# Two MLPs: the norm's row factor moves behind PSUM, and the modulation sums of the projections move into the attentions

**Profile.** One profiled execution on the slowest core, in us unless ns is written; L12 is line 12 of the kernel. 1 busy time (PEld: TensorE's weight loads), 2 busy tenths in 40 slices (PEclk: granted clock), 3 DMA queues, 4 the chain that ended last, 5 costly groups with the idle time before them and its releaser, 6 DMA issues. The chain is left out here.

```text
span 3371.3 us, 47340 instructions
## 1 busy us (share of the span) xinstructions
PE 3112.6 (92%) x18304; PEld 2688.1 (80%) x18304; DVE 1759.8 (52%) x2701; ACT 1159.7 (34%) x1812; POOL 302.2 (9%) x268
## 2 busy tenths in 40 slices
PE   3999887999998899889999998999999999899997
PEld 2678775888887678768887897899999898778885
DVE  8538686554545547663333445554344345554343
ACT  3243633222222344534443332243223332243222
POOL 0000210101002000102223000010001100010001
PEclk8999898999999999789999999999999999999998
DMA  6201042333332111222222111122322211122322
GB/s 261 67 16 63 8 162 83 112 111 107 113 111 103 42 34 51 82 88 95 93 93 94 57 45 44 51 88 83 104 85 95 78 45 45 57 94 86 108 86 89
DMA packets 102380, 280.27 MB, mean 83 GB/s; under 512 B 35904, under 2 KB 36032, under 8 KB 100832
## 3 DMA queue, kind: packets, MB, share of 16 engines
q1 hardware_dynamic: 97568, 262.39, 23.2%
q0 software_dynamic: 3808, 10.38, 1.0%
q10 hardware_dynamic: 864, 5.57, 0.4%
HBM read 276.17 MB, written 2.10 MB: 83 GB/s over the span
## 5 line engine op out<-in xcount | busy, mean ns | idle before, releaser
L340 PE MATMUL ps<-h_hi,hi_ring 128*128 128x512 f32 (+1 forms) x2416 | 829.5, 343 | 91.1 <-DVE h_lo L657 62.7
L259 ACT ACTIVATE hi_ring<-ring 128x1024 fp32r<-128x1024 f32 (+1 forms) x410 | 420.0, 1025 | 1138.6 <-PE ps L340 1098.4
L340 PE MATMUL ps<-h_lo,hi_ring 128*128 128x512 f32 (+1 forms) x2416 | 801.2, 332 | 0.0
L340 PE MATMUL ps<-h_hi,lo_ring 128*128 128x512 f32 (+1 forms) x2416 | 799.0, 331 | 0.0
L269 DVE TENSOR_TENSOR lo_ring<-ring,hi_ring 128x1024 fp32r<-128x1024 f32 (+1 forms) x410 | 486.1, 1186 | 580.9 <-ACT hi_ring L259 576.8
L340 PEld LDWEIGHTS ps<-h_hi,hi_ring 128*128 128x128 f32 x2416 | 465.3, 193 | 172.7 <-issue 105.7
L340 PEld LDWEIGHTS ps<-h_lo,hi_ring 128*128 128x128 f32 x2416 | 466.3, 193 | 45.0 <-issue 3.3
L340 PEld LDWEIGHTS ps<-h_hi,lo_ring 128*128 128x128 f32 x2416 | 463.7, 192 | 41.9
L340 PE MATMUL ps<-ffn_operand,hi_ring 128*128 128x264 f32 (+1 forms) x2112 | 479.8, 322 | 1.5 <-DVE lo_ring L269 1.5
L340 PEld LDWEIGHTS ps<-ffn_operand,hi_ring 128*128 128x128 f32 x2112 | 350.7, 188 | 35.0 <-issue 1.8
L340 PE MATMUL ps<-ffn_operand,lo_ring 128*128 128x264 f32 (+1 forms) x1056 | 339.4, 321 | 0.0
(11 more groups left out here) (351 smaller groups left out, 3805.9 us busy)
## 6 DMA issues: line engine op xcount, KB each, us to landing
ring<-weights_dram SPq DMA_DIRECT2D x334, 512.0 KB, 3.3
mod_ring<-w_mod_dram SPq DMA_DIRECT2D x64, 512.0 KB, 4.1
ring<-weights_dram SPq DMA_DIRECT2D x76, 384.0 KB, 3.0
arena<-w_mod_dram SPq DMA_DIRECT2D x32, 512.0 KB, 4.0
x<-x_dram SPq DMA_DIRECT2D x1, 3072.0 KB, 16.6
arena<-c_rows_dram ACTq DMA_DIRECT2D x3, 1024.0 KB, 6.5
arena<-ret_decay_dram POOLq DMA_DIRECT2D x2, 1056.0 KB, 6.4
silu_rows<-c_rows_dram ACTq DMA_DIRECT2D x2, 1024.0 KB, 5.4
```

The lines of the kernel that those rows point to most:

```text
L259: self.nc.scalar.activation(self.hi_ring[:, g % SPLIT, 0:w], self.ring[:, g % RING, 0:w], ACT.Copy).then_inc(self.hi, 1)
L340: ins = nc.tensor.matmul(out[0:m, c:c + n], w, a[:, t0:t0 + n], start=first and k == 0 and p == 0, stop=last and k == kts - 1 and p == 2)
```

**Timings so far.**

| what | value |
|---|---|
| median of 3 runs | 3371.03 us (3370.32 to 3378.36) |
| profiled execution: time, span | 3373.12 us, 3371.3 us |
| busy share TensorE, VectorE, ScalarE, GpSimd | 92%, 52%, 34%, 9% |
| TensorE's waits for the norm's `h_lo` (L657), four norms | 62.7 us |
| starts of the first four steps of the first MLP tile, layer 1 | 1467.93, 1469.34, 1470.73, 1472.18 |
| starts of the first three steps of the first MLP tile, layer 0 | 529.74, 531.89, 534.13 |
| one modulation sum (L450, 128x1024) | 1.22 us, and 0.07 us to read the accumulator |
| landing of a 512 KB `w_mod` block | 4.0 to 4.1 us |
| start to start of matmuls, 512 / 256 / 264 columns | 0.23 / 0.115 / 0.12 us |
| `part_hi`, `part_lo` of one weight block | 1.04 us on ScalarE, 1.21 us on VectorE |
| VectorE busy, 455 to 515 us | 60.00 of 60.00 us |

**Computes.**

```python
for l in range(2):
    mod = silu(c) @ w_mod[l] + b_mod[l]          # 6 x 1024, and the same of c_ctx for the context
    sh1, sc1, ga1, sh2, sc2, ga2 = split(mod, 6)
    h = rmsnorm(x, g_norm1[l]) * (1 + sc1) + sh1
    p = h @ w_in[l]                              # Fourier mix, mLSTM and latent attention of it
    x = x + ga1 * (concat(y_f, y_m, y_a) @ w_out[l])
    h = rmsnorm(x, g_norm2[l]) * (1 + sc2) + sh2
    x = x + ga2 * (square(relu(h @ w_up[l])) @ w_down[l])     # w_up 1024 x 4096
    # layer 0 does the same for the 256 context tokens
```

**Modification.** In both MLPs the operand is now x times gain, without the row factor; the shift follows it as extra columns of the operand (two in layer 0, where both streams have one; in layer 1 the 512 tokens are laid as 2 x 256 and each half is followed by two copies). VectorE multiplies each hidden product by the row factor as it leaves PSUM and copies the product of the shift columns, which ScalarE then adds as the bias of the relu. Root and reciprocal follow the parting instead of going ahead of it. The modulation sums that ran in the out projections (16 blocks in layer 0, 8 in layer 1, two sums each) run in the latent attentions, in place in two slots: each block is loaded once for each of its two sums. Layer 0 does three blocks beside the input products, two sums in each of the first two attention units, and one in each further unit; layer 1 does one sum a unit. There are 24 units in layer 0, of which the last 8 are context queries on 256 keys, and 16 in layer 1.

```diff
 def segments(tokens):
+    if tokens == LAT + 4:
+        return [(0, 0, tokens // 2), (512, tokens // 2, tokens // 2)]

+class SumsInPlace:
+    def load(self, sp, first, stop):
+        for i in range(first, stop):
+            for c in range(2):
+                if i:
+                    sp.wait_ge(self.made.sem, self.made.at(2 * (i - 1) + c + 1))
+                sp.dma_start(self.slots[:, c, :], core.dram["w_mod"][self.l * MOD_BLOCKS + self.first + i]).then_inc(self.landed[c].sem, 16)
+    def sums(self, dve, n):
+        for at in range(self.given, min(self.given + n, 2 * self.count)):
+            i, c = divmod(at, 2)
+            dve.wait_ge(self.landed[c].sem, self.landed[c].at(16 * (i + 1)))
+            slot = self.slots[:, c, :]
+            core.nc.vector.scalar_tensor_tensor(slot, slot, 1.0, self.rows[:, c, :], ALU.mult, ALU.mult,
+                                                accum_out=core.mod_sum[:, self.first + i, c:c + 1]
+                                                ).then_inc(self.made.sem, 1)

+class LateNorm:
+    def on_act(self, act):
+        core.nc.scalar.activation(self.shift_columns(self.h_hi), self.shifts(), ACT.Copy).then_inc(self.hi.sem, 1)
+        for k in range(KT):
+            for (x, c), hi in zip(self.pieces(core.x[:, k, 0:n]), self.wide_pieces(self.h_hi[:, k, :], LAT // 2 + 2)):
+                ins = core.nc.scalar.activation(hi, x, ACT.Copy, scale=core.gain[:, 1, k, c:c + 1])
+            ins.then_inc(self.hi.sem, 1)
+            if k == 3:
+                act.wait_ge(self.summed.sem, self.summed.at(1))
+                core.nc.scalar.activation(self.rstd[:, 0:n], self.acc[:, 0:n], ACT.Sqrt, bias=core.eps[:, 0:1],
+                                          scale=1.0 / D).then_inc(self.root.sem, 1)
+    def on_dve(self, dve):
...
+        for k in range(KT):
+            dve.wait_ge(self.hi.sem, self.hi.at(k + 2))
...
+                ins = v.scalar_tensor_tensor(lo, x, core.gain[:, 1, k, c:c + 1], hi, ALU.mult, ALU.subtract)
+            ins.then_inc(self.ready.sem, 1)
+        dve.wait_ge(self.root.sem, self.root.at(1))
+        v.reciprocal(self.rstd[:, 0:n], self.rstd[:, 0:n]).then_inc(self.inverse.sem, 1)
+    def apply(self, buf, dst, slot):
+        for (out, c), ps, (scale, _) in zip(self.pieces(dst), self.wide_pieces(buf, 512), self.pieces(self.rstd)):
+            v.tensor_tensor(out, ps, scale, ALU.mult)
+        src = self.product_shift(buf)
+        return v.tensor_copy(self.bias[:, slot, 0:src.shape[1]], src)
+    def relu(self, dst, slot):
+        for t0, t1, c in self.groups:
+            ins = self.core.nc.scalar.activation(dst[:, t0:t1], dst[:, t0:t1], ACT.Relu, bias=self.bias[:, slot, c:c + 1])

 # squared_relu_mlp, TensorE, ScalarE, VectorE
-                            product_parts(nc, core.buf(i), w, kts, src, tokens,
+                            product_parts(nc, core.buf(i), w, kts, src, norm.width if b0 == 0 else tokens,
...
-                            nc.scalar.activation(r, core.buf(i)[:, 0:tokens], ACT.Relu).then_inc(core.free.sem, 1)
                             act.wait_ge(core.free.sem, t * per + core.free.at(BUFS + i + 1))
+                            norm.relu(r, i % 2).then_inc(norm.written.sem, 1)
...
+                            core.computed(dve, t, i, per)
+                            dve.wait_ge(ready.sem, t * Q_TILES + ready.at(max(i - 1, 0)))
+                            norm.apply(core.buf(i), r, i % 2).then_inc(core.free.sem, 1)
+                            if mods:
+                                mod.sums(dve, t, i, per_mod)
                             dve.wait_ge(squared.sem, t * Q_TILES + squared.at(i + 1))
...
 # latent_attention, VectorE
+    heads = min(3, max(0, mods - len(units) // 2))
                 core.part_lo(dve, 0, j + SPLIT)
+                if mods and j < heads:
+                    mod.sums(dve, 2)
...
                     peak_of(u + 1)
+                if mods:
+                    mod.sums(dve, 1 + (u < 2 * (mods - heads) - len(units)))
                 if u:
                     finish(u - 1)
 # build
-                    out_projection(core, h, mix, tokens, lambda j, c: core.mod[:, 2, j, c:c + 1], some, tmp, mod)
+                    out_projection(core, h, mix, tokens, lambda j, c: core.mod[:, 2, j, c:c + 1], some, tmp)
```

More of the change, by code:

```diff
@@ L68 @@
 MOD_FOURIER = KT
+MOD_LATE = MOD_FIRST + MOD_FOURIER
 FOURIER_BLOCKS, LATENT_BLOCKS = 2, 4
@@ L171, in __init__ @@
         self.added = self.counter("squares_added")
-        self.mod_used = 0
+        self.mod_used, self.mod_elsewhere = 0, 0
         self.names = 0
@@ L416, in load @@
         sp.dma_start(self.ring[:, g % MOD_RING, :],
-                     core.dram["w_mod"][t * inner + g]).then_inc(core.mod_landed[g % MOD_RING], 16)
+                     core.dram["w_mod"][t * inner + (g + core.mod_elsewhere)]).then_inc(core.mod_landed[g % MOD_RING], 16)
     def feed(self, sp, n=None):
@@ L493, in close, with __init__, finish @@
         self.steps.close(self.n)
+class SumsInPlace:
+    def __init__(self, core, l, first, count, rows, slots):
+        self.l = l
+        self.core, self.first, self.count, self.rows, self.slots = core, first, count, rows, slots
+        self.landed = [core.counter(f"late_mod_landed_{c}") for c in range(2)]
+        self.made = core.counter("late_mod_sum_done")
+        self.steps, self.n = core.counter("mod_steps"), 0
+        self.given = 0
+    def load(self, sp, first, stop):
+        core = self.core
+        for i in range(first, stop):
[4 more added lines that the diff above has]
+    def sums(self, dve, n):
+        core = self.core
+        for at in range(self.given, min(self.given + n, 2 * self.count)):
[5 more added lines that the diff above has]
+                                                ).then_inc(self.made.sem, 1)
+            self.given = at + 1
+    def finish(self, dve):
+        core, v = self.core, self.core.nc.vector
+        self.sums(dve, 2 * self.count)
+        dve.wait_ge(self.made.sem, self.made.at(2 * self.count))
+        step = Steps(dve, self.steps)
+        b0, b1 = self.first, self.first + self.count
+        at = P_BMOD + self.l * MOD_BLOCKS
+        b = core.param[:, at + b0:at + b1]
+        mod = core.mod[:].rearrange("p s k c -> p (s k) c")[:, b0:b1, :]
+        step(v.tensor_tensor(mod, core.mod_sum[:, b0:b1, :], b[:, :, None].to_broadcast([P, b1 - b0, 2]), ALU.add))
+        if b0 <= 4 * KT < b1:
+            gn = core.param[:, P_G2 + self.l * KT:P_G2 + (self.l + 1) * KT]
+            step(v.scalar_tensor_tensor(core.gain[:, 1, :, :], core.mod[:, 4, :, :], 1.0,
+                                        gn[:, :, None].to_broadcast([P, KT, 2]), ALU.add, ALU.mult))
+        self.n = step.n
+    def close(self):
+        for s in self.landed:
+            s.close(16 * self.count)
+        self.made.close(2 * self.count)
+        self.steps.close(self.n)
+        self.core.mod_elsewhere += self.count
@@ L614, in __init__ @@
         self.summed, self.root, self.inverse, self.made, self.hi, self.ready = (
-            core.counter("norm_" + n) for n in ("summed", "root", "inverse", "made", "hi", "ready"))
+            core.counter(n) for n in ("norm_summed", "norm_root", "norm_inverse", "tmp_tile_written", "norm_hi", "norm_ready"))
         self.acc = core.ps[:, 4:6, :].rearrange("p b n -> p (b n)")
@@ L801, in out_projection, with mlp_width, __init__, pieces @@
         ready.close(KT)
-def squared_relu_mlp(core, norm, acts, tokens, gates, groups, mods):
+def mlp_width(tokens):
+    return tokens + (2 if tokens == ALL else 4)
+class LateNorm:
+    def __init__(self, core, tokens, groups, h, rstd, bias):
+        self.core, self.tokens, self.groups, self.rstd, self.bias = core, tokens, groups, rstd, bias
+        self.width = mlp_width(tokens)
+        self.h_hi, self.h_lo = (part[:, :, 0:self.width] for part in h)
+        self.summed, self.root, self.inverse, self.written, self.hi, self.ready = (
+            core.counter(n) for n in ("norm_summed", "norm_root", "norm_inverse", "tmp_tile_written", "norm_hi",
+                                      "norm_ready"))
+        self.acc = core.ps[:, 4:6, :].rearrange("p b n -> p (b n)")
+    def pieces(self, ap):
+        if len(self.groups) == 1:
+            return [(ap.rearrange("p (b n) -> p b n", b=2), 0)]
+        return [(ap[:, t0:t1], c) for t0, t1, c in self.groups]
+    def wide_pieces(self, ap, width):
+        if len(self.groups) == 1:
+            return [ap[:, 0:2 * width].rearrange("p (b n) -> p b n", b=2)[:, :, 0:LAT // 2]]
+        return [ap[:, t0:t1] for t0, t1, c in self.groups]
+    def shift_columns(self, h):
+        if len(self.groups) == 1:
+            return h.rearrange("p k (b n) -> p k b n", b=2)[:, :, :, LAT // 2:]
+        return h[:, :, self.tokens:self.tokens + 2]
+    def shifts(self):
+        shift = self.core.mod[:, 3, :, :]
+        return shift[:, :, 0:1, None].to_broadcast([P, KT, 2, 2]) if len(self.groups) == 1 else shift
```

(96 more changed lines are left out.)

**Effect.** The kernel now needs 1.7% more time.

The changed kernel takes 3425.88 us (median of 4 runs, 3424.15 to 3432.84) beside 3370.68 us before: 1.017 times the time, 95% interval 1.0157 to 1.0183. The profiled execution has a span of 3422.4 us.

The account below looks back on a forecast made before the run. The prediction took TensorE, 92% busy, to bound the kernel. A gain of 38 us at the MLP entrances less 26 of costs gave -12, so 3359 us, range 3344 to 3376.

Parts of the forecast that it names:

- the two entrances: Start of each layer's MLP: less TensorE idle time, gaining about 25 us in layer 0 and about 13 in layer 1.
- 26 of costs: Attention sums and reloads about 13 us in layer 0 and 1 in layer 1, split products 7, late rescale about 5.
- the rescale stands behind the parting of the next weights: MLP, VectorE: tile 7 reaches the down product about 1 us late per quarter, about 5 us in all.
- The attention: Sums and reloads show in context units and units with two sums: about 13 us in layer 0, 1 in layer 1.
- The split: Layer 1's hidden products run as 2 x 258 columns, costing 768 x 0.01 = 7 us.
- The stated way to the other side: Two slots reload late: attention grows by 30, each quarter's chain by 2 to 3 us, 3380; chance of slower 0.15.

**Why the prediction was wrong.**

The forecast was 3359 us (3344 to 3376), 12 us faster, as a gain of 38 at the two entrances less 26 of costs. The kernel became 55 us slower.

**The main cause.** In layer 0's MLP the change also moved the two modulation sums of each hidden tile from behind the tile's parting to ahead of it. (Parting means the copy and the difference, "lo", by which VectorE splits the hidden tile into two fp32r parts.) The `w_mod` block that they read is asked for only when VectorE has parted a further weight block, and lands about 4 to 6 us later, so VectorE stands still in these tiles with the copy and lo still to do. With those blocks asked for two weight blocks earlier, and nothing else changed, the changed kernel takes 3346.23 us instead of 3425.88; that step alone takes only 6 us off the kernel before (3365.96 instead of 3372.38). With only the order put back, the changed kernel takes 3369.4 us. With only this order put into the kernel before, that one takes 3449.74. So it takes both, the order and the late request: with either taken back alone the loss of 55 us is gone, and with the early request the gain that it had hidden shows too.

**The step that failed.** The forecast counted for the hidden tiles only that the rescale stands behind the parting of the next weights, "about 1 us late per quarter, about 5 in all". It put at nothing the modulation sums that now stand ahead of the hidden tile's parting, with the wait for their data. The profile of the kernel before named the wait: 186.2 us of VectorE's idle time ahead of the sums, ended by the `w_mod` DMA. Its rows showed tiles with sums of 8.7 to 8.9 us on average although copy and lo ran inside that wait: a little over TensorE's 8.40 already, made good only in the four tiles without sums of each quarter. Moving 1.5 us out of the wait made the hidden tile 10 to 12 us long, and from then on VectorE paced TensorE there: 23.6 us of waits for PSUM, and 39.7 for hidden parts, among them 8.5 to 8.8 at the end of each of the four quarters, where the forecast had 1. The rest is TensorE's speed: its mean granted clock is 0.92 to 0.97 in those stretches of hidden tiles, which are broken by idle times, instead of 1.00, and its busy time in the first MLP is 559.6 us, against 545.2 with the early request, for the same matmuls. The waits (63.3) and the slower matmuls (14.4) are the 77.7 us by which this MLP is longer than with the early request.

The Trainium skill's page "DMA: Bandwidth & Descriptors", section "Anatomy of one DMA — SWDGE (gpsimd) path", says that DMA engines don't wait on semaphores, and that any such wait is served on the issuing sequencer before dispatch. That section is about GpSimd's path; the trace agrees on SyncE's queue: the `w_mod` request leaves at 556.15, 0.59 us behind a weight request, which itself leaves (555.56) only after VectorE's parting ended (555.39).

**What was right.** The entrances: in layer 0 the time from the out projection's last matmul to the second hidden tile fell from 43.7 to 18.1 us, a gain of 26 (forecast 25, although it took the first tile of before to be done at 547.5, and it was at 545.6); in layer 1 from 26.6 to 13.9, about 13 (forecast 13). **The attention** cost less than forecast: in layer 0 the out projection's parting starts 9.1 us later (430.5 to 439.6; forecast 13), mostly in the eight context units, most of which last 1.9 to 3.0 us each instead of 1.4, and in layer 1 no cost stands out of the 6 to 9 us by which that stretch differs between executions (forecast 1). **The split** of layer 1's products runs at 0.1195 us per 258 columns, against 0.2275 for 512, so 768 x 0.0115 = 9 us (forecast 7). These give -26 - 13 + 9 + 9 = -21. With the early request in both kernels the change is in fact 20 us faster (3346.23 beside 3365.96), and against the kernel before it is 26.

**The stated way to the other side** was two slots that reload too slowly in the attention, and 2 to 3 us more at each quarter: 3380 (attention 30 instead of 14 and four quarters at 2 to 3 add up to 3383 to 3387). The attention's reloads did not do it, and the end of a quarter was 8.5 to 8.8 us late, not 2 to 3, for a reason that this way did not name.

**What to carry to other kernels.**

When an operation is moved ahead of others on one engine, move its waits with it: ask what ended the idle time ahead of it, and what had been done inside that idle time. A wait that costs next to nothing because other work fills part of it becomes the pace when that work is taken out of it; here 1.5 us of work moved behind a wait of 4 to 6 us cost 77 us over 32 hidden tiles. The lead of a load was set here by what stands ahead of it in its queue, although its ring has four buffers: two places earlier in the queue made the same order harmless.

**What was not expected.**

The total of the wait tells little. VectorE waited 186.2 us for `w_mod` before and 203.5 after, a difference of 17 us beside a loss of 55; with only the order put back the wait fell to 95.7 us, and the time came back only to that of before (3369.4 us). VectorE's wait for relu and square ahead of the copy had grown from 46.5 to 112.7 us there; whether that or the `w_mod` wait that was left kept the last 23 us isn't shown. Stretches of the same code differ by 6 to 9 us between profiled executions (374.37 and 367.9 us before the change, 367.05 and 375.6 with it, from the second Fourier stage to the second out projection), so that single stages should not be read finer than that.
